# Attention scores on split keys and queries in a one-core encoder layer

## The chip, the cores and the metric

The kernel runs on one core of one Trainium2 chip. The metric is the device time of one execution in microseconds (us); the core has five engines with queues of their own: TensorE (PE, with its weight loads as PEld), VectorE (DVE), ScalarE (ACT), GpSimd (POOL) and SyncE (SP), which issues nearly all DMAs here. Work on different engines is ordered by semaphores alone: an instruction raises one, another engine waits for its count.

## What is computed

One encoder layer on two requests (1024 and 512 tokens, together 1536 columns, D = 1024): a mixer, a cross attention on 256 memory rows for each request, a SwiGLU. The change touches the query projection and the attention alone:

```python
def memory_cross_attention(hn, mem, norm_mem_g, w_q, w_kv, w_xo):
    mn = rmsnorm(mem, norm_mem_g)
    q = (hn @ w_q).reshape(bsz, L, XATTN_HEADS, XATTN_HEAD_DIM)
    k, v = jnp.split(mn @ w_kv, 2, axis=-1)
    s = jnp.einsum("blhd,bmhd->bhlm", q, k) * (XATTN_HEAD_DIM ** -0.5)
    p = jax.nn.softmax(s, axis=-1)
    o = jnp.einsum("bhlm,bmhd->blhd", p, v).reshape(bsz, L, D_MODEL)
    return o @ w_xo
```

with 4 heads of 256 channels.

## The kernel before

Activations lie transposed, channels on partitions: a tile is 128 channels by 1536 tokens, and a block is 512 of these tokens (NB = 3 blocks). Nearly every matmul is a *split product*: each operand is held as a high part (a copy in the type fp32r, made by ACT) and a low part (the residual, made by DVE), and `product` (lines 813 to 818) issues three fp32r matmuls, low by high, high by low, high by high. A weight slot (128 by 1024) is loaded by SP into `WR` (two buffers), copied by ACT to `WHI` (`hi`), and DVE subtracts to `WLO` (`lo`); PE waits for the count `wlo`.

**The q stage** has 8 weight slots; a slot gives one tile of queries, three blocks of 8 products (24 matmuls) each. `first_pair` runs slots 0 and 1 (the row norms are summed on PE in between), a loop runs the other six, block by block. Six PSUM banks go round, so a block waits for the block six before it to be evacuated (`evac`). DVE multiplies a finished block by the row norms `RB` into `QS` (`queries`, lines 2283 to 2295), SP stores a tile of 768 KB to DRAM (`scratch_Q`), and ACT does nothing but `hi` of the coming weight slots, `lo` of which DVE does between the tiles.

**The attention** runs over 12 steps n = 0..11 (head h, block b). For each, SP loads the queries `QL` (512 KB, two buffers) and at a new head the keys `KL`; the scores are plain fp32 matmuls. The engines' orders, per step:

- PE: `turned(n)`, eight transposes of the probabilities `PB`; `scores(n + 2)`, 8 fp32 matmuls of 256 columns, each of which stands in the trace as two instructions; `weighted(n)`, 12 matmuls of 512 columns with the values `VU`.
- ACT (lines 1559 to 1594): the high part of the turned probabilities `PT`, four exponentials `PB` of step n + 2 (`softmax`), the high part of the output `ON` of step n.
- DVE (2298 to 2337): the low part of `PT` (step n), `maxima(n + 2)` (two reductions `smx` and their scaling `snm`), the low part of `ON` (step n), `probs(n + 2)` (reciprocal `sri`, four scalings of `PB`).

ACT waits for DVE's `maxima` before the exponentials, DVE waits for ACT's high parts before each low part, and PE's `weighted(n)` waits for the low part of `PT`. At the end of the attention ACT and DVE also split weight slot 1 of the next stage, xo (`hi`, `lo`), and PE runs a part of its slot 0.

Of the kernel before, what the change touches and what calls it, by code (L numbers as in the profile page):

```python
# [25 lines left out]
P = 128  # L26
# [90 lines left out]
def build(nc, io, scratch):  # L117
# [90 lines left out]
    NT = at("NT", 88, [BLK])  # L208
    QS = at("QS", 66, [2, T])
    XR = at("XR", 66, [2, T])  # L210
    KL = at("KL", 48, [2, 2, M2])
# [3 lines left out]
    QL = at("QL", 80, [2, 2, BLK])  # L215

    def low(name, kb, shape, dt=F32):

        return nc.alloc_sbuf_tensor_at(name, [P] + shape, dt, offset=base + int(kb * K))

    YL = low("YL", 0, [HT, C, NC])
    WO += [low(f"WO{q}", S5B_KB[q], [QUAD, 2, P]) for q in range(1, GROUPS // QUAD)]
# [32 lines left out]
    W_d = nc.dram_tensor("scratch_VW", (P, GROUPS, 2 * (ROW + GP)), F32).ap()  # L255
    K_d = KV_d[0:KT]
    VV_d = [v.rearrange("e p (m d) -> e p m d", d=P) for v in
# [119 lines left out]
    def _(sp):  # L377
# [200 lines left out]
        wo(3, False)  # L578
        def queries(i):
            for par in range(2):  # L580
                weights(SLOT0["q"] + par + 2, par, i)
                sp.wait_ge(evac, RES0["q"] + NB * (par + 1) + 2 * NB * i)
                sp.dma_start(tile_of(Q_d, 2 * i + par), QS[:, par, :]).then_inc(S(f"q_stored{par}"), 16)

        def load_memory(h):

            sp.dma_start(KL[:, h % 2], K_d[2 * h:2 * h + 2].rearrange("e p m -> p e m")
                         ).then_inc(S(f"memory_in{h % 2}"), 16)

# [8 lines left out]
        def load_queries(n):  # L598
            h, b = divmod(n, NB)
            sp.dma_start(QL[:, n % 2], Q_d[2 * h:2 * h + 2, :, blk(b)].rearrange("e p t -> p e t")  # L600
                         ).then_inc(S(f"queries_in{n % 2}"), 16)

        queries(0)

        for par in range(2):
            sp.wait_ge(S(f"kv_stored{par}"), 192)
            sp.wait_ge(S(f"q_stored{par}"), 16)
        for n in range(2):
            load_memory(n)
            load_values(n)  # L610
        sp.wait_ge(S("rms"), 2 * NB)
        for n in range(2):
            load_queries(n)
        with nc.sync.Fori(1, 4) as i:
            queries(i)
        for par in range(2):
            sp.wait_ge(S(f"q_stored{par}"), 64)
        for n in range(2, HEADS * NB):
            h, b = divmod(n, NB)
            sp.wait_ge(S("scores"), 2 * (n - 1))  # L620
            load_queries(n)
            if b == 1 and 1 <= h < HEADS - 1:
                load_memory(h + 1)
# [188 lines left out]
    def _(pe):  # L812
# [261 lines left out]
        first_pair("q", lambda k: (S("hn_lo"), k + 1), 1)  # L1074
        slots("q", 4, K8, xin, first=1)

# [3 lines left out]
        def scores(n):  # L1080
            h, b = divmod(n, NB)
            if n == 1:
                pe.wait_ge(evac, RES0["xo"])
            par, mem = n % 2, slice(b * BLK // T_PROMPT * NMEM, (b * BLK // T_PROMPT + 1) * NMEM)
            pe.wait_ge(S(f"queries_in{par}"), 16 * (n // 2 + 1))
            pe.wait_ge(S(f"memory_in{h % 2}"), 16 * (h // 2 + 1))
# [221 lines left out]
    def _(act):  # L1308
# [246 lines left out]
        split_residual("wo", 1)  # L1555
        hi_pair("q", 0, NB, 1)
        with nc.scalar.Fori(1, 4) as i:
            for par in range(2):
                hi_pair("q", i, NB, par)


        nc.scalar.activation(rcol[:, 0:1], epsc[:], ACT.Exp)
        act.wait_ge(S("q_stored0"), 64)

# [11 lines left out]
        for n in range(HEADS * NB):  # L1576
            h, b = divmod(n, NB)
            if n == HEADS * NB - 2:
                hi(SLOT0["xo"] + 1, RES0["xo"])
            if n:  # L1580
                act.wait_ge(S("att_out"), 2 * n)
            for m in range(2):
                act.wait_ge(S("p_turned"), 2 * n + m + 1)
                if n == m == 0:
                    act.wait_ge(S("q_stored1"), 64)
# [215 lines left out]
    def _(dve):  # L1801
# [480 lines left out]

        def queries(i, par):
            dve.wait_ge(S(f"q_stored{par}"), 16 * i)
            for b in range(NB):
                V.tensor_tensor(QS[:, par, blk(b)], take(RES0["q"] + NB * par + b, i, 2 * NB), RB[:, blk(b)],
                                ALU.mult).then_inc(evac, 1)

        queries(0, 0)
        lo(SLOT0["q"] + 2)  # L2290
        queries(0, 1)
        with V.Fori(1, 4) as i:
            for par in range(2):
                lo(SLOT0["q"] + par + 1, 2 * i)
                queries(i, par)

# [16 lines left out]

        for n in range(2):
            maxima(n)
            probs(n)
        for n in range(HEADS * NB):
# [3 lines left out]
            for m in range(2):  # L2321
                dve.wait_ge(S("pt_hi"), 2 * n + m + 1)
                if n == m == 0:
                    dve.wait_ge(S("q_stored1"), 64)
# [472 lines left out]
```

## Time and profile before

| what | us |
|---|---|
| median of 3 runs (2432.92 to 2438.96) | 2433.53 |
| the profiled execution | 2435.23 |
| its span, first to last instruction | 2433.5 |
| PE busy | 2408.2 (99%) |
| DVE busy | 1642.0 (67%) |
| ACT busy | 771.1 (32%) |
| POOL busy | 256.3 (11%) |
| chain that ended last, PE's share | 93% |
| chain, DVE's and ACT's shares | 3% and 1% |

The granted TensorE clock is at 9 tenths or more in all forty slices of the page (mean 0.999), that is, at the upper of its two levels, 2.4 GHz. A busy share is a mean over stages: the q stage lies at 1060 to 1186 us of the span and the attention at 1186 to 1281 us, and what bounds them is read there.

### The profile page before, as it was taken

Reading aid. Unit: us, or ns where it says so; the run is one execution under the profiler, and the core shown is the slowest. Engines: PE = TensorE matmul, PEld = TensorE weight load, DVE = VectorE, ACT = ScalarE, POOL = GpSimd, SP = SyncE. Lnnn points to the kernel's source line nnn. Section 1 sums busy time; section 2 is a strip of 40 time slices with the busy share of each in tenths; the row PEclk is TensorE's granted clock in tenths of the full one; section 3 lists DMA queues with packets and bytes.
Section 4 is the critical chain, followed back from the end, with each engine's and each line's share of the span. In section 5 each row is a group of like instructions: output and inputs, shape, how many; then the busy total and the mean of one; then the engine's idle time right before and its main releaser. Section 6 shows DMA issues by size and latency. Waiting matters only on the chain.

```text
span 2433.5 us, 34372 instructions
## 1 busy us (share of the span) xinstructions
PE 2408.2 (99%) x12524; PEld 2185.0 (90%) x12524; DVE 1642.0 (67%) x3028; ACT 771.1 (32%) x1277; POOL 256.3 (11%) x263
## 2 busy tenths in 40 slices
PE   8999999999999999999999999999999999999998
PEld 6788887788889888888889999999999999999997
DVE  7735453578883884262474687888888788777776
ACT  6401110322223431130352253433333343333333
POOL 0088860000000220000000000001001000000000
PEclk9999999999999999999999999999999999999999
DMA  7532227742227542213332122233232622222222
GB/s 248 162 135 89 77 80 127 209 126 78 73 86 212 207 186 78 95 50 122 114 113 87 44 70 69 83 102 103 91 106 100 257 79 68 76 76 83 76 76 76
DMA packets 121662, 267.25 MB, mean 110 GB/s; under 512 B 15552, under 2 KB 67264, under 8 KB 121536
## 3 DMA queue, kind: packets, MB, share of 16 engines
q1 hardware_dynamic: 113552, 239.85, 31.0%
q0 software_dynamic: 6688, 22.55, 2.5%
q10 hardware_dynamic: 1296, 3.17, 0.4%
q8 instruction: 80, 1.31, 0.2%
q14 instruction: 46, 0.38, 0.0%
HBM read 200.55 MB, written 67.08 MB: 110 GB/s over the span
## 4 chain that ended last, share of the span: by engine, by line
PE 93%; DVE 3%; ACT 1%; DMA 1%; issue 1%; SPq 0%; DVEq 0%; ACTq 0%
PE bank L816 30%; PE bank L818 30%; PE bank L817 30%; PE bank L1062 1%; ACT PB L1570 1%; DVE ON L1827 1%; DVE PT L1827 1%; PE bank L1057 0%; DVE PB L2311 0%; PE bank L1009 0%; DVE smx L2303 0%; PE bank L1016 0%; DMA scratch_KV<-KVS 0%; DMA MEM<-memT 0%; ACT ON L1310 0%
## 5 line engine op out<-in xcount | busy, mean ns | idle before, releaser
L816 PE MATMUL bank<-XN,WLO 128*128 128x512 f32 x1200 | 468.7, 391 | 0.6 <-issue 0.6
L817 PE MATMUL bank<-XN,WHI 128*128 128x512 f32 x1200 | 467.8, 390 | 0.0
L818 PE MATMUL bank<-XN,WHI 128*128 128x512 f32 x1200 | 467.8, 390 | 0.0
L816 PE MATMUL bank<-XH,EL 128*128 128x384 f32 x1232 | 412.8, 335 | 0.0
L817 PE MATMUL bank<-XL,EH 128*128 128x384 f32 x1232 | 412.2, 335 | 0.0
L818 PE MATMUL bank<-XH,EH 128*128 128x384 f32 x1232 | 412.2, 335 | 0.0
L816 PEld LDWEIGHTS bank<-XN,WLO 128*128 128x128 f32 x1200 | 225.4, 188 | 48.8 <-issue 1.8
L817 PEld LDWEIGHTS bank<-XN,WHI 128*128 128x128 f32 x1200 | 225.4, 188 | 47.1 <-issue 0.5
L818 PEld LDWEIGHTS bank<-XN,WHI 128*128 128x128 f32 x1200 | 225.4, 188 | 46.7
L816 PE MATMUL bank<-AF,EL 128*128 128x384 f32 (+2 forms) x704 | 237.0, 337 | 0.5 <-DVE HR L2465 0.3
L817 PE MATMUL bank<-AF,EH 128*128 128x384 f32 (+2 forms) x704 | 235.9, 335 | 0.0
L818 PE MATMUL bank<-AF,EH 128*128 128x384 f32 (+2 forms) x704 | 235.8, 335 | 0.0
L816 PEld LDWEIGHTS bank<-XH,EL 128*128 128x128 f32 x1232 | 231.4, 188 | 0.3
L817 PEld LDWEIGHTS bank<-XL,EH 128*128 128x128 f32 x1232 | 231.4, 188 | 0.3
L818 PEld LDWEIGHTS bank<-XH,EH 128*128 128x128 f32 x1232 | 231.4, 188 | 0.0
L1310 ACT ACTIVATE EH<-RAW 128x512 fp32r<-128x512 f32 x219 | 137.7, 629 | 253.8 <-PE bank L818 253.8
L1310 ACT ACTIVATE WHI<-WR 128x1024 fp32r<-128x1024 f32 x92 | 97.1, 1056 | 365.2 <-PE bank L818 294.7
L1310 ACT ACTIVATE EH<-SW 128x512 fp32r<-128x512 f32 x176 | 110.6, 629 | 226.7 <-PE bank L818 170.9
L2465 DVE TENSOR_TENSOR HR<-bank,HR 128x384 f32<-128x384 f32 x304 | 158.9, 557 | 32.3 <-PE bank L818 31.5
L1822 DVE TENSOR_TENSOR WLO<-WR,WHI 128x1024 fp32r<-128x1024 f32 x92 | 120.4, 1308 | 80.8 <-ACT WHI L1310 69.0
L2342 DVE TENSOR_TENSOR EL<-SW,EH 128x512 fp32r<-128x512 f32 x176 | 121.6, 691 | 70.3 <-ACT EH L1310 65.4
L2342 DVE TENSOR_TENSOR EL<-RAW,EH 128x512 fp32r<-128x512 f32 x219 | 151.0, 690 | 21.6 <-ACT EH L1310 14.3
(295 smaller groups left out, 3760.7 us busy)
## 6 DMA issues: line engine op xcount, KB each, us to landing
RAW<-W_all SPq DMA_DIRECT2D x131, 512.0 KB, 3.6
WR<-W_all SPq DMA_DIRECT2D x92, 512.0 KB, 4.6
scratch_G<-GS SPq DMA_DIRECT2D x16, 768.0 KB, 3.8
scratch_VW<-TB POOLq DMA_DIRECT2D x16, 544.0 KB, 3.4
XS<-xT SPq DMA_DIRECT2D x8, 768.0 KB, 6.0
scratch_CO<-COS SPq DMA_DIRECT2D x8, 768.0 KB, 5.9
COL<-scratch_CO SPq DMA_DIRECT2D x8, 768.0 KB, 4.3
G2L<-scratch_G SPq DMA_DIRECT2D x8, 768.0 KB, 5.8
```

Of the source, the lines that this page charges most:

```text
L816: pe_mm(out, w[1], x[0], start=first, stop=False, skip_group_check=onto)
L817: pe_mm(out, w[0], x[1], start=False, stop=False, skip_group_check=onto)
L818: return pe_mm(out, w[0], x[0], start=False, stop=last, skip_group_check=onto)
L1062: last = nc.tensor.matmul((o[:, ::-1] if d else o).rearrange("p (s t) -> p s t", t=2), WO[q][:, g, d, :], h, start=False, stop=d == 0 and ...
L1310: return nc.scalar.activation(out, in_, ACT.Copy, scale=scale)
L1570: nc.scalar.activation(PB[:, par, lt, :], PS[2 * par + lt // 2][:, (lt % 2) * NMEM:(lt % 2 + 1) * NMEM], ACT.Exp, scale=SCALE, bias=snm[:, ...
L1822: V.tensor_tensor(WLO[:, par, :], WR[:, par, :], WHI[:, par, :].bitcast(F32), ALU.subtract).then_inc(wlo, 1)
L1827: return V.tensor_tensor(out, full, part.bitcast(F32), ALU.subtract)
L2342: V.tensor_tensor(EL[p][:], src, EH[p][:].bitcast(F32), ALU.subtract).then_inc(S("entry_lo"), 1)
L2465: V.tensor_tensor(h, PS[4 + r][:, 0:HB], h, ALU.add).then_inc(S("down_added"), 1)
```

## The change

- The plain fp32 scores become split products: keys and queries get a high and a low part, `scores` issues 24 fp32r matmuls of 256 columns in place of 16 fp32 instructions.
- The parts are made in the q stage. Of the 8 key tiles (256 KB) each is loaded by SP into `KF`, copied by ACT to `KH`, its residual made by DVE, and both stored. Of the 24 query blocks each is multiplied by DVE into `QF` (one buffer), copied by ACT to `QH`, its residual made by DVE (`QT`), and both parts (256 KB each) stored block by block; `QH` and `QT` have two buffers. ACT does these copies ahead of the `hi` of a later weight slot.
- The loads of the attention double: two parts of queries for a step (512 KB each), two parts of keys for each of the 8 pairs of head and request (256 KB each). The loads of the first steps move to q slots 2 and 7.
- The last q slot runs its three blocks side by side (`last_pair`), so that a part of `XN` is free for a buffer of queries.
- ACT starts the exponentials only when all stores of the queries have landed (before: those of the even tiles; the odd ones a little later), because `PB` now lies where `QF` and `QH` were.
- DVE's order in the attention: `probs(n + 1)` comes directly after the low part of `PT` of step n and ahead of `maxima(n + 2)`; before, `probs(n + 2)` stood at the end of the step, ahead of the low part of `PT` of the next.

The core of the diff:

```diff
         for par in range(2):
-            sp.wait_ge(S(f"q_stored{par}"), 64)
+            sp.wait_ge(S(f"q_stored{par}"), 16 * NB * KT)
...
+            queries_store(j)
...
-        slots("q", 4, K8, xin, first=1)
+        slots("q", 3, K8, xin, first=1)
+        last_pair("q", None)
...
-                    last = nc.tensor.matmul(out, QL[:, par, k, lt * P:(lt + 1) * P], KL[:, h % 2, k, mem],
-                                            start=k == 0, stop=k == 1)
+                    last = product(out, (QL[par][0][:, k, cols], QL[par][1][:, k, cols]),
+                                   (KL[:, u % 2, 0, k, :], KL[:, u % 2, 1, k, :]), k == 0, k == 1)
...
+            copy(KH[:], KF[:]).then_inc(S("x_hi"), 1)
+            for b in range(NB):
+                n = NB * j + b
+                act.wait_ge(evac, RES0["q"] + n + 1)
+                if n >= 2:
+                    act.wait_ge(S(f"q_stored{n % 2}"), 32 * (n // 2))
+                copy(QH[:, n % 2, :], QF[:]).then_inc(S("x_hi"), 1)
+            if j + 1 < KT:
+                hi(SLOT0["q"] + j + 2, RES0["q"] + NB * (j + 1))
         nc.scalar.activation(rcol[:, 0:1], epsc[:], ACT.Exp)
-        act.wait_ge(S("q_stored0"), 64)
+        for par in range(2):
+            act.wait_ge(S(f"q_stored{par}"), 16 * NB * KT)
+            act.wait_ge(S(f"kv_stored{par}"), 192 + 16 * KT)
...
+        def queries(j):
+            dve.wait_ge(S("x_hi"), KT + 4 * j + 1)
+            rest(KT_LO[:], KF[:], KH[:]).then_inc(S("x_lo"), 1)
             for b in range(NB):
+                n = NB * j + b
+                dve.wait_ge(S("x_lo"), KT + 4 * j + b + 1)
+                V.tensor_tensor(QF[:], take(RES0["q"] + n), RB[:, blk(b)], ALU.mult).then_inc(evac, 1)
+                dve.wait_ge(S("x_hi"), KT + 4 * j + b + 2)
+                rest(QT[:, n % 2, :], QF[:], QH[:, n % 2, :]).then_inc(S("x_lo"), 1)
+        for j in range(KT):
+            if j:
+                lo(SLOT0["q"] + j + 1)
+            queries(j)
...
                 rest(PT[:, 1, m, :], PS[4 + m][:], PT[:, 0, m, :]).then_inc(S("pt_staged"), 1)
+            if n + 1 < HEADS * NB:
+                probs(n + 1)
             if n + 2 < HEADS * NB:
                 maxima(n + 2)
...
-            if n + 2 < HEADS * NB:
-                probs(n + 2)
```

## Rows read from the trace of the kernel before

**Rows 1.** Busy time by stretch, q stage: PE, PEld, DVE, ACT, POOL, clock, DMA share, GB/s.

```profile
1060.00:1186.25 126.25, 126.25 (x553) 103.51 (x552) 35.19 (x45) 13.38 (x15) 0.00 (x0) 1.00 0.28 98
```

**Rows 2.** Timeline, one attention step on DVE and ACT: start, us, engine, line, operation.

```profile
1198.51 0.68 DVE L2303 TENSOR_REDUCE smx<-bank 128x2 f32<-128x512 f32 x1
1199.43 0.47 ACT L1570 ACTIVATE PB<-bank,snm 128x256 f32<-128x256 f32 x1 [2.44 <-DVE snm L2304]
1201.24 1.09 ACT L1310 ACTIVATE ON<-bank 128x512 fp32r<-128x512 f32 x2
1201.88 1.29 DVE L1827 TENSOR_TENSOR ON<-bank,ON 128x512 fp32r<-128x512 f32 x2 [1.69 <-ACT ON L1310]
1203.09 0.17 DVE L2309 RECIPROCAL sri<-ssm 128x4 f32<-128x4 f32 x1
1204.35 1.28 DVE L1827 TENSOR_TENSOR PT<-bank,PT 128x512 fp32r<-128x512 f32 x2
```

**Rows 3.** Timeline, the same step on PE: transposes, scores, first matmul of weighted.

```profile
1201.51 1.03 PE L1104 MATMUL bank<-ident,PB 128*128 128x128 f32 x8
1202.38 3.62 PE L1092 MATMUL bank<-KL,QL 128*128 128x256 f32 x16
1205.68 0.55 PE L816 MATMUL bank<-PT,VU 128*128 128x512 f32 x1
```

**Rows 4.** Chain of waits: the first reduction of steps 0 and 9 (start, us).

```profile
1198.59 0.61 DVE smx L2303
...
1262.50 0.61 DVE smx L2303
```

**Rows 5.** Timeline, DVE, ACT and PE where q slot 1 passes into slot 2.

```profile
1081.04 1.89 DVE L2286 TENSOR_TENSOR QS<-bank,RB 128x512 f32<-128x512 f32 x3
1082.84 1.22 DVE L1822 TENSOR_TENSOR WLO<-WR,WHI 128x1024 fp32r<-128x1024 f32 x1
...
1078.19 1.05 ACT L1310 ACTIVATE WHI<-WR 128x1024 fp32r<-128x1024 f32 x1
...
1088.33 0.39 PE L816 MATMUL bank<-XN,WLO 128*128 128x512 f32 x1
```

**Rows 6.** Groups of instructions: copy and residual of 512 columns (busy, mean ns).

```profile
L1310 ACT ACTIVATE EH<-RAW 128x512 fp32r<-128x512 f32 x219 | 137.7, 629 | 253.8 <-PE bank L818 253.8
...
L2342 DVE TENSOR_TENSOR EL<-RAW,EH 128x512 fp32r<-128x512 f32 x219 | 151.0, 690 | 21.6 <-ACT EH L1310 14.3
```

**Rows 7.** DMA issues: count, KB each, median us from issue to landing.

```profile
scratch_Q<-QS SPq DMA_DIRECT2D x8, 768.0 KB, 3.7
...
scratch_KV<-KVS SPq DMA_DIRECT2D x8, 256.0 KB, 4.4
...
yT<-HR SPq DMA_DIRECT2D x8, 224.0 KB, 2.0
```

**Rows 8.** Timeline, DVE and SP where the q stage passes into the attention.

```profile
1186.45 0.69 DVE L2286 TENSOR_TENSOR QS<-bank,RB 128x512 f32<-128x512 f32 x1 [4.75 <-PE bank L818]
1187.32 0.35 SPq L583 DMA_DIRECT2D scratch_Q<-QS  x1
...
1190.63 7.96 SPq L600 DMA_DIRECT2D QL<-scratch_Q  x3
```

**Rows 9.** Timeline, ACT and DVE: weight slot 1 of xo.

```profile
1266.15 1.05 ACT L1310 ACTIVATE WHI<-WR 128x1024 fp32r<-128x1024 f32 x1
...
1268.25 1.22 DVE L1822 TENSOR_TENSOR WLO<-WR,WHI 128x1024 fp32r<-128x1024 f32 x1
```

**Rows 10.** Timeline, PE: two neighbouring split matmuls of 384 columns.

```profile
1266.51 0.34 PE L817 MATMUL bank<-ON,WHI 128*128 128x384 f32 x1
...
1266.68 0.35 PE L818 MATMUL bank<-ON,WHI 128*128 128x384 f32 x1
```

**Rows 11.** Timeline, PE: the first and the last of the kernel's first twelve matmuls.

```profile
8.31 0.77 PE L816 MATMUL bank<-MN,WLO 128*128 128x512 f32 x1 [8.31 <-DVE MN L1955]
...
13.14 0.63 PE L818 MATMUL bank<-MN,WHI 128*128 128x512 f32 x1
```

More of the change, by code:

```diff
@@ L208, in build @@
     NT = at("NT", 88, [BLK])
[L209 removed]
+    QF, QH, QT = at("QF", 64, [BLK]), at("QH", 66, [2, BLK], F32R), at("QT", 70, [2, BLK], F32R)
+    KF, KH, KT_LO = at("KF", 74, [M2]), at("KH", 76, [M2], F32R), at("KT_LO", 78, [M2], F32R)
     XR = at("XR", 66, [2, T])
[L211 removed]
+    KL = at("KL", 48, [2, 2, 2, NMEM], F32R)
     VU = at("VU", 56, [2, 2, 2, 2, P], F32R)
@@ L214, in build @@
     PT = at("PT", 72, [2, 2, BLK], F32R)
-    QL = at("QL", 80, [2, 2, BLK])
+    QL = [[at("QL00", 80, [2, BLK], F32R), at("QL01", 84, [2, BLK], F32R)], [at("QL10", 88, [2, BLK], F32R)]]
     def low(name, kb, shape, dt=F32):
         return nc.alloc_sbuf_tensor_at(name, [P] + shape, dt, offset=base + int(kb * K))
+    QL[1].append(low("QL11", 18, [2, BLK], F32R))
     YL = low("YL", 0, [HT, C, NC])
@@ L255, in build @@
     W_d = nc.dram_tensor("scratch_VW", (P, GROUPS, 2 * (ROW + GP)), F32).ap()
-    K_d = KV_d[0:KT]
+    K_d = [KV_d[0:KT]] + [nc.dram_tensor(f"scratch_K{n}", (KT, P, M2), F32).ap() for n in range(2)]
+    QQ_d = [Q_d, nc.dram_tensor("scratch_QR", (KT, P, T), F32).ap()]
     VV_d = [v.rearrange("e p (m d) -> e p m d", d=P) for v in
@@ L578, in _, with keys_load, keys_store, queries_store @@
         wo(3, False)
[L579 to L588, printed above, removed]
+        def keys_load(j):
+            sp.dma_start(KF[:], K_d[0][j]).then_inc(S("memory_in0"), 16)
+        def keys_store(j):
+            sp.wait_ge(S("x_lo"), KT + 4 * j + 1)
+            for to, part in zip(K_d[1:], (KH, KT_LO)):
+                sp.dma_start(to[j], part[:].bitcast(F32)).then_inc(S(f"kv_stored{j % 2}"), 16)
+        def queries_store(j):
+            for b in range(NB):
+                n = NB * j + b
+                sp.wait_ge(S("x_lo"), KT + 4 * j + b + 2)
+                for to, part in zip(QQ_d, (QH, QT)):
+                    sp.dma_start(to[j][:, blk(b)], part[:, n % 2, :].bitcast(F32)
+                                 ).then_inc(S(f"q_stored{n % 2}"), 16)
+        def load_keys(u):
+            h, m = u // 2, slice(u % 2 * NMEM, (u % 2 + 1) * NMEM)
+            for part in range(2):
+                sp.dma_start(KL[:, u % 2, part].bitcast(F32),
+                             K_d[1 + part][2 * h:2 * h + 2, :, m].rearrange("e p m -> p e m")
+                             ).then_inc(S(f"memory_in{u % 2}"), 16)
         def load_values(u):
@@ L599, in load_queries @@
             h, b = divmod(n, NB)
-            sp.dma_start(QL[:, n % 2], Q_d[2 * h:2 * h + 2, :, blk(b)].rearrange("e p t -> p e t")
-                         ).then_inc(S(f"queries_in{n % 2}"), 16)
-        queries(0)
+            for part in range(2):
+                sp.dma_start(QL[n % 2][part][:].bitcast(F32),
+                             QQ_d[part][2 * h:2 * h + 2, :, blk(b)].rearrange("e p t -> p e t")
+                             ).then_inc(S(f"queries_in{n % 2}"), 16)
+        sp.wait_ge(evac, RES0["q"])
         for par in range(2):
             sp.wait_ge(S(f"kv_stored{par}"), 192)
[L607 to L615, printed above, removed]
+        keys_load(0)
+        for j in range(KT):
+            weights(SLOT0["q"] + j + 2, j % 2)
+            keys_store(j)
+            if j + 1 < KT:
+                keys_load(j + 1)
+            if j == 2:
+                for u in range(2):
+                    load_values(u)
+                for par in range(2):
+                    sp.wait_ge(S(f"q_stored{par}"), 96)
+                sp.wait_ge(S("rms"), 2 * NB)
+                load_queries(0)
+            if j == KT - 1:
+                for par in range(2):
+                    sp.wait_ge(S(f"kv_stored{par}"), 192 + 16 * KT)
+                for u in range(2):
+                    load_keys(u)
+                sp.wait_ge(S("xn_free"), KT + 4)
+                load_queries(1)
+            queries_store(j)
         for par in range(2):
-            sp.wait_ge(S(f"q_stored{par}"), 64)
+            sp.wait_ge(S(f"q_stored{par}"), 16 * NB * KT)
         for n in range(2, HEADS * NB):
@@ L621, in _ @@
             load_queries(n)
-            if b == 1 and 1 <= h < HEADS - 1:
-                load_memory(h + 1)
+            if n - 2 in LAST_ROUND[:-2]:
+                load_keys(LAST_ROUND.index(n - 2) + 2)
             if n - 4 in LAST_ROUND[:-2]:
@@ L1555, in _ @@
         split_residual("wo", 1)
[L1556 to L1559, printed above, removed]
+        for j in range(KT):
+            act.wait_ge(S("memory_in0"), 16 * (j + 1))
+            if j:
+                act.wait_ge(S(f"kv_stored{(j - 1) % 2}"), 192 + 32 * ((j - 1) // 2 + 1))
+            copy(KH[:], KF[:]).then_inc(S("x_hi"), 1)
+            for b in range(NB):
+                n = NB * j + b
[3 more added lines that the diff above has]
+                copy(QH[:, n % 2, :], QF[:]).then_inc(S("x_hi"), 1)
+            if j + 1 < KT:
+                hi(SLOT0["q"] + j + 2, RES0["q"] + NB * (j + 1))
         nc.scalar.activation(rcol[:, 0:1], epsc[:], ACT.Exp)
-        act.wait_ge(S("q_stored0"), 64)
+        for par in range(2):
+            act.wait_ge(S(f"q_stored{par}"), 16 * NB * KT)
+            act.wait_ge(S(f"kv_stored{par}"), 192 + 16 * KT)
         def softmax(n):
@@ L2280, in _ @@
         residual("wo", 1, True)
-        def queries(i, par):
-            dve.wait_ge(S(f"q_stored{par}"), 16 * i)
+        def queries(j):
+            dve.wait_ge(S("x_hi"), KT + 4 * j + 1)
+            rest(KT_LO[:], KF[:], KH[:]).then_inc(S("x_lo"), 1)
             for b in range(NB):
[L2286 to L2295, printed above, removed]
+                n = NB * j + b
+                dve.wait_ge(S("x_lo"), KT + 4 * j + b + 1)
+                V.tensor_tensor(QF[:], take(RES0["q"] + n), RB[:, blk(b)], ALU.mult).then_inc(evac, 1)
+                dve.wait_ge(S("x_hi"), KT + 4 * j + b + 2)
+                rest(QT[:, n % 2, :], QF[:], QH[:, n % 2, :]).then_inc(S("x_lo"), 1)
+        for j in range(KT):
+            if j:
+                lo(SLOT0["q"] + j + 1)
+            queries(j)
         def maxima(n):
@@ L2312, in probs @@
                                 ).then_inc(S("probs"), 1)
-        for n in range(2):
-            maxima(n)
-            probs(n)
+        maxima(0)
+        probs(0)
+        maxima(1)
         for n in range(HEADS * NB):
```

11 lines of the change are left out of this document (4 added, 7 removed).

## Prediction

> **What bounds the kernel now.** I read the table of busy time by stretch first. In the q stage PE works in all 126.25 us while DVE works 35.2 and ACT 13.4 [rows 1]: PE sets that stage, and there is room for more splitting, as long as no PE wait comes of it. Then the timeline and the chain of waits over the attention. There the chain runs through DVE and ACT, although PE looks as busy as ever. One step is a closed ring [rows 2]: first reduction at 1198.51, first exponential at 1199.43 (0.92 later), high part of ON at 1201.24 (1.81, four exponentials), its low part at 1201.88 (0.64), reciprocal at 1203.09 (1.21), low part of PT at 1204.35 (1.26, reciprocal and four scalings), and the next reduction 1.20 later: 7.04 us. DVE's only gap in it, 1.69 us, waits for ACT. PE's step holds the transposes (1201.51), the scores (16 instructions in 3.62 us, 0.217 apart) and `weighted` from 1205.68 to the next transposes, one ring later at 1208.55, at most 2.87 [rows 3]: it is nearly full too, but no DVE or ACT piece of the ring waits for it. From step 0 to step 9 the reduction moves by 63.91 us, 7.10 a step [rows 4]; the steps whose output is cut in four pieces are the longer ones.
>
> **The scores.** 24 fp32r matmuls of 256 columns replace 16 instructions of 0.217. The trace shows no fp32r matmul of 256 columns. Transposes of 128 columns, each with a weight load of its own, come 1.03/8 = 0.13 apart at most [rows 3], split matmuls of 384 columns 0.17 apart [rows 10]. Most likely is a value near two thirds of the latter, 0.115: 2.8 us a step, 0.8 less than now; from both sides it is 2.6 (half the fp32 pace, 0.109) to 4.1 us. PE's step becomes about 1.0 + 2.8 + 2.8 = 6.6 us. But the ring does not hold the scores.
>
> **The new order of DVE.** `probs` moves from ahead of PT's low part to behind it. The ring then reads: PT low 1.20, scaling 1.26, reduction 0.92, exponentials 1.81, ON high 0.64, ON low 1.21, again 7.04 us [rows 2]. The six terms are the same, only turned round, because DVE still goes through all of them in order and ACT still waits for the reduction ahead of ON's high part. PE now has over 0.4 us to spare in it. So the steps 0 to 9 gain nothing: 0 us, and 7.10 a step stays. Below that it can't go while this ring holds; above, only if PE's step passes 7.04.
>
> **The q stage.** A block now costs a multiplication 0.69 [rows 8], a copy 0.63 and a residual 0.69 [rows 6], one after the other through the single `QF`, with some 0.04 for each hand-over: 2.13 us, three of them and the key tile some 8 of a slot's 16.3 us (three blocks of 5.44, the distance of two multiplications, 4.75 + 0.69 [rows 8]; a matmul 5.44/24 = 0.227). In most slots PE covers this. Not at the start. There `RB` is ready only at 1081.04, when slot 0 has long been waiting. Now `hi` of slot 2 is done by 1079.24, `lo` at 1082.84, and slot 2 starts at 1088.33 without a wait [rows 5]. In the change this `hi` stands in ACT's queue behind the three copies of slot 0: key residual until 1081.77, block 0 until 1083.90, block 1 until 1086.03, the multiplication of block 2 until 1086.76. Its copy needs the buffer of block 0, so the stores of block 0. These are issued 0.15 and 0.55 us after its residual (1083.86). For their landing, a 224 KB store took 2.0, a 256 KB one in the crowded first stage 4.4, and 768 KB 3.7 [rows 7], 3.31 the last time, in a quiet stage [rows 8]. I take 2.9 for the pair from the first issue, near the quiet end: 1086.95. Copy 0.67, `hi` 1.05, `lo` 1.23 [rows 5, 6] give 1089.9, and PE stands 1.6 us behind it. Bounds: 1.4 (no wait for the store) to 3.4 (4.4 from the second issue). Later slots have over 6 us of slack for the same chain. Eight key tiles (one copy and one residual each) are in these sums; their loads and stores, and the double stores of queries on SP's queue, put off the weight load of slot j + 2 to some 3 us after slot j - 1 ends, still 13 us before its copy can start: 0.
>
> **The start of the attention.** Now the last block is multiplied at 1186.45 [rows 8] and the reduction of step 0's loop stands at 1198.51 [rows 2], 12.06 later. In the change the last slot's three blocks end side by side, 0.68 apart (three matmuls of 0.227). Counted from the last: the first of them goes in at -1.36, three passes of 2.13 end at 5.05, or 5.2 with a short wait for the first one's store. Only then go the last two stores, 0.15 + 2.9: 8.2. ACT's exponentials wait for exactly these. From there rows 2 give: exponentials of step 0, 1.81 and 0.12 for the last sum, scaling 1.26, reduction 0.92, exponentials of step 1 1.81, PT high 0.64, PT low 1.20, scaling 1.26: 9.0, so the same reduction stands at 17.2. That is 5.2 us later. Before, the odd tiles' stores were hidden behind the first two softmaxes; this cover is gone. Bounds: landings of 2.0 and 4.4 from the second issue give 16.6 and 21.0, so 4.5 to 9.0 us. The queries of step 2, also released at 8.2, are there by about 13 and needed at 13 to 17: no term.
>
> The Trainium skill, DMA: Bandwidth & Descriptors, section "Anatomy of one DMA", puts a DMA at about 2.0 us plus its bytes at 436 GB/s, fitted on GpSimd's path; the 224 KB store (2.0 us here) is quicker than the 2.5 that this gives, and by it, as an estimate, a pair would take 3.2 and the sum grow by 0.6 us. The rows decide.
>
> **The end of the attention.** `lo` of xo's slot 1 waited for the scaling of step 11 and began at 1268.25, though ACT's part was done at 1267.20 [rows 9]. With the scaling behind PT's low part it begins at 1267.24, and all after it (PT's low part, `weighted(10)`, then PE without a gap) is 1.0 us sooner: -1.0, with 0 as the other bound. The scaling of step 11 then lies under `weighted(10)`.
>
> **Sum.** 1.6 + 0 + 5.2 - 1.0 = +5.8 us (4.8 to 11.4 by the bounds). The profiled execution took 2435.23, of which 1.7 lies outside the span: 2441.0. It stands 1.7 above the median of the runs, 2433.53, so for the median I say 2439.3.
>
> **Rivals.** *The array falls to half pace.* PE now pauses from the end of `scores(1)` (6.4) to the first transposes (11.4), 5 us; before it never did there. The only longer pause is the kernel's start, 8.31 us, and the twelve matmuls behind it come (13.14 - 8.31)/11 = 0.44 apart [rows 11], the pace of 1.2 GHz, against 0.227 in the q stage. Half pace from the transposes on for those 5 us puts the scores of step 2 at 18.4 and holds the second reduction and ON by 0.8 to 1.0 us: 2440.3; were it to last through whole steps (13 us in place of 7.1), 6 us for each. Against it: the pause is shorter than the one shown. The Trainium skill, TensorE: Matmul & The Clock Gate, section "Why this matters for your kernels", has the rule that idle gaps of PE between bursts send it back to the half clock; by that rule this case holds, and no pause of 5 us in the trace tries it.
>
> *PE is the bound after all.* Its step is full to 0.1 us now [rows 3], and it could be that the ring only fits by chance. Then nine steps gain 0.5 to 0.7 each: 2439.3 - 5.4 = 2433.9. Against it: no DVE or ACT piece waits for PE.
>
> *Slower, by the pace of the split scores.* If each 256-column matmul is held by its weight load, they cost up to 0.17 [rows 10]: 4.1 us, PE's step 7.9, and with ten steps 0.8 over the ring, +8: 2447. It decides from 0.13 on, where PE's step passes 7.04. Against it: transposes with half the columns and a load each run at 0.13 or less.
>
> *Loads come late.* In steps 6 and 9 the queues bring 2 MB in 7.04 us, some 300 GB/s. Two buffers give a load over 10 us, and only these two steps are at risk: +2 to +4, 2442.
>
> **How the numbers follow.** A measurement of this kernel can tell about 0.3%, 7.3 us, from no change: the borders are 2426.2 and 2440.8. Chances: forecast 0.62 (of it 0.20 above the border, since both landings may be long), half pace 0.12 (half of it above), PE the bound 0.10 (0.03 below the lower border, if the start is shorter too), weight loads 0.09, late loads 0.07 (0.06 above). Faster 0.03, same 0.56, slower 0.41. The range runs from PE as the bound, 2434, to the forecast's upper bound with most of the rivals above it, 2448; 2439.3 + 5.6 = 2444.9 is the forecast's own upper end.
>
> **What would show it.** Right: PE idle some 1.6 us ahead of q slot 2, released by `lo`; ACT's first exponential some 8 us behind the last query block, released by a store; the reduction of step 0 to that of step 9 again 64 us; PE with gaps in each step. Wrong: a ring shorter than 7.0, which would say that I misread what waits for what; scores above 3.2 us a step; a first exponential within 4 us of the q stage; matmuls 0.4 apart in step 0.

## The result and the profile after

The changed kernel takes 2440.34 us (median of 14 runs, 2438.80 to 2445.31); the kernel before, in the same job, 2433.40 (14 runs). The ratio is 1.0029 with an interval of 1.0022 to 1.0036: 6.9 us slower. The interval leaves out 1, and the difference lies just inside the 0.3% that the prediction took as its border. The prediction said 2439.3 and a range of 2434 to 2448.

The profiled executions stand 5.9 us apart (2441.15 against 2435.23) and their spans 5.7 (2439.2 against 2433.5); all that follows accounts for these. That the medians stand 6.9 apart comes from where each profiled execution lies: that of before 1.8 above its median, that of after 0.8. The first view is the page of after, busy time by engine. (The chain that ended last has the shares of before: PE 93%, DVE 3%, ACT 1%.)

```profile
PE 2404.5 (99%) x12620; PEld 2183.3 (90%) x12620; DVE 1659.6 (68%) x3060; ACT 789.8 (32%) x1309; POOL 256.6 (11%) x263
```

PE has 3.7 us less work (2408.2 before) and the kernel is longer. The waits of PE from the q stage to the attention's end (engine, operation waiting, what ended the wait: sum, times, longest) show where the idle time went:

```profile
PE bank L1138 <- DVE PB L2354: 5.2, 1, 5.2
PE bank L848 <- DVE PT L1869: 3.7, 8, 1.4
PE bank L848 <- DVE WLO L1864: 1.6, 1, 1.6
PE bank L848 <- DVE QF L2331: 0.9, 1, 0.9
```

The third line is q slot 2, the fourth and the first are the start of the attention, and the second is PE waiting a little in most steps, where before it hardly waited at all (1.5 us in the same stretch, in two waits). The same places in the timeline (start, us, engine, line, operation; in brackets the idle time before it and what ended it), q slot 2 first:

```profile
1086.51 0.63 ACT L1344 ACTIVATE QH<-QF 128x512 fp32r<-128x512 f32 x1 [1.87 <-DMA scratch_QR<-QT]
1087.05 1.04 ACT L1344 ACTIVATE WHI<-WR 128x1024 fp32r<-128x1024 f32 x1
...
1088.12 1.23 DVE L1864 TENSOR_TENSOR WLO<-WR,WHI 128x1024 fp32r<-128x1024 f32 x1 [0.25 <-ACT WHI L1344]
...
1089.48 0.49 PE L848 MATMUL bank<-XN,WLO 128*128 128x512 f32 x1 [1.58 <-DVE WLO L1864]
...
1188.56 0.33 SPq L598 DMA_DIRECT2D scratch_Q<-QH  x1
...
1192.12 0.63 ACT L1344 ACTIVATE QH<-QF 128x512 fp32r<-128x512 f32 x1 [2.19 <-DMA scratch_QR<-QT]
...
1193.86 0.43 SPq L598 DMA_DIRECT2D scratch_QR<-QT  x1
...
1196.33 0.47 ACT L1614 ACTIVATE PB<-bank,snm 128x256 f32<-128x256 f32 x1 [2.07 <-issue]
...
1199.71 1.97 PE L1138 MATMUL bank<-ident,PB 128*128 128x128 f32 x8 [5.18 <-DVE PB L2354]
...
1205.40 0.68 DVE L2346 TENSOR_REDUCE smx<-bank 128x2 f32<-128x512 f32 x1
...
1276.58 0.50 PE L848 MATMUL bank<-PT,VU 128*128 128x512 f32 x1 [1.36 <-DVE PT L1869]
```

At 1086.51 ACT's third query copy waits for a store, the split of the weights stands behind it, and PE behind that. At 1192.12 it waits for a store once more; the first exponential comes at 1196.33, when the last store has landed ("issue": a semaphore that the trace does not tie to an instruction; SP, which waits for the same stores, issues its next load at 1196.23), and the reduction of step 0's loop at 1205.40, where before it stood at 1198.51 [rows 2]. The last row is `weighted(10)`, from which PE runs on without such gaps. Then the chain of waits, the first reductions of steps 0 and 9, which answer to [rows 4]:

```profile
1205.48 0.61 DVE smx L2346
...
1269.37 0.61 DVE smx L2346
```

63.89 us for nine steps, as before (63.91): 7.10 a step. In that stretch PE is busy for 61.40 us; before it was busy for all of it but 0.06.

### The profile page after: what moved, and what is told of

Same layout as the page of the kernel before. It is cut to its first block, busy times and chain, and to the rows that moved or that the text cites. A ratio compares the mean times of both kernels' runs of the same rounds, so it can differ in the third digit from the quotient of the medians.

```text
span 2439.2 us, 34673 instructions
## 1 busy us (share of the span) xinstructions
PE 2404.5 (99%) x12620; PEld 2183.3 (90%) x12620; DVE 1659.6 (68%) x3060; ACT 789.8 (32%) x1309; POOL 256.6 (11%) x263
## 4 chain that ended last, share of the span: by engine, by line
PE 93%; DVE 3%; ACT 1%; DMA 1%; issue 1%; SPq 0%; DVEq 0%; ACTq 0%
PE bank L848 30%; PE bank L850 30%; PE bank L849 30%; PE bank L1094 1%; ACT PB L1614 1%; DVE PT L1869 1%; DVE PB L2354 1%; PE bank L1089 0%; DVE ON L1869 0%; DVE smx L2346 0%; DMA WK<-scratch_VW 0%; PE bank L1041 0%; DMA scratch_QR<-QT 0%; DMA scratch_KV<-KVS 0%; ACT ON L1344 0%
```

## The experiments

All times are medians; ratios are against the kernel before, measured in the same job (2433.78, 2433.89 and 2433.80 in the three jobs).

### The two starts

**e1: the weights ahead of the queries.** The split of q slot 2's weights moves ahead of slot 0's query blocks, on ACT and on DVE.

```diff
+        hi(SLOT0["q"] + 2, RES0["q"] + NB)
         for j in range(KT):
...
-            if j + 1 < KT:
+            if 0 < j < KT - 1:
                 hi(SLOT0["q"] + j + 2, RES0["q"] + NB * (j + 1))
...
+        lo(SLOT0["q"] + 2)
         for j in range(KT):
-            if j:
+            if j > 1:
                 lo(SLOT0["q"] + j + 1)
             queries(j)
```

> Only the split of q weight slot 2 is moved ahead of the key and query copies of slot 0, on ScalarE and on VectorE; all else is the changed kernel, which took 6.9 us more than the kernel before. Theory (the wait of 1.6 us ahead of slot 2 is the split's place in the queue): PE's gap ahead of slot 2 is gone, 1.6 us off, so about +5.3 us against the kernel before. Rival (PE would meet another wait there, an evacuation or a store): the gap changes its releaser and the time stays at +6.9.

Measured: 2438.63, ratio 1.0019 (1.0010 to 1.0028), 4.9 us over before and 2.1 below the 6.9 of the change. The two intervals overlap a little, so the waits of the trace carry the argument. The waits of PE over the same stretch:

```profile
PE bank L1138 <- DVE PB L2356: 4.6, 1, 4.6
PE bank L848 <- DVE PT L1870: 3.6, 8, 1.3
PE bank L848 <- DVE QF L2332: 0.9, 1, 0.9
```

The wait for `WLO` is gone and the others stay, the first of them 0.6 shorter. The stall at slot 2 was the queue's doing and cost about what its wait shows.

**e2: own buffers for the last three query blocks.** In the last q slot `QH` and `QT` go to buffers (`QH2`, `QT2`) that nothing else holds, so neither the third copy nor the first exponentials wait for a store of that slot (352 and 320 count all stores but those). SP's loads of the queries from step 2 on wait no longer for these stores either.

```diff
-                for to, part in zip(QQ_d, (QH, QT)):
-                    sp.dma_start(to[j][:, blk(b)], part[:, n % 2, :].bitcast(F32)
+                for to, part in zip(QQ_d, (QH2[:, b], QT2[:, b]) if j == KT - 1 else (QH[:, n % 2], QT[:, n % 2])):
+                    sp.dma_start(to[j][:, blk(b)], part.bitcast(F32)
...
-            act.wait_ge(S(f"q_stored{par}"), 16 * NB * KT)
+            act.wait_ge(S(f"q_stored{par}"), (352, 320)[par])
```

> The last q slot's query parts get buffers of their own (in XN's low tiles 2 and 3, free by then), so that the exponentials need not wait for the last stores, nor the third block's copy for the first one's store. Theory (the attention starts late because of the stores): the first exponential comes right behind the first reduction, some 2.6 us sooner counted from the last query block (8.6 now), so about 2.6 us off: +4.3 against the kernel before. Rival (the queries of step 2 or PE's half pace come next and hold the first reduction in the loop): less than 1 us off, +6 or more.

Measured: 2438.57, ratio 1.0021 (1.0012 to 1.0030), 2.1 below the change. Its profiled execution lies well above its median (2444.27), so only distances within it are read:

```profile
1191.20 0.63 ACT L1348 ACTIVATE QH<-QF 128x512 fp32r<-128x512 f32 x1 [12.86 <-DVE QF L2340]
...
1195.42 0.63 ACT L1348 ACTIVATE QH<-QF 128x512 fp32r<-128x512 f32 x1 [1.48 <-DVE QF L2340]
1196.07 1.28 ACT L1610 ACT_TABLE_LOAD   x1
...
1197.70 0.47 ACT L1620 ACTIVATE PB<-bank,snm 128x256 f32<-128x256 f32 x1
```

From the first copy to the first exponential it is 6.50 us, 9.15 in the change (1187.18 to 1196.33): 2.65 less. No store stands between, only ACT's table load, which had lain under the stores, and DVE's first maxima, done at about the same time. But then PE waits 1.2 us for the queries of step 2, which are still loading, and step 0 takes 8.8 us in this execution. Part of what the buffers give is eaten by the next late thing. Two of PE's waits from the q stage to the attention's end, and the busy time by stretch behind the first of them (the column after the engines is the granted clock):

```profile
PE bank L852 <- DVE WLO L1873: 3.4, 1, 3.4
...
PE bank L852 <- DMA QL<-scratch_QR: 1.2, 1, 1.2
```

```profile
1090.00:1093.00 3.00, 2.37 (x6) 1.91 (x7) 2.27 (x4) 0.63 (x1) 0.00 (x0) 0.50 1.02 303
```

They show why this execution is so long, and it is not the new buffers. Ahead of q slot 2, which e2 leaves as in the change, the first pair of stores took 5.0 us from its first issue (1082.65 to the third copy at 1087.67) where it took 3.2 in the change, and PE waited 3.4 us for `WLO`. Behind that wait the granted clock stood at 0.50, and 14 matmuls came 0.43 apart in place of 0.227. Against the change, that is 1.8 us more of waiting and 2.9 of slow matmuls, 4.7 of the 5.7 us above the median. So the stall at slot 2 has a dear form too, in an execution where the store lands late; whether the other long executions (2445.31 of the change) are of this kind, no trace shows.

**e8 and e12: the last slot block by block.** Both run the last q slot in turn as the other seven, so that only one block is left at its end; e8 leaves the load of step 1's queries ahead of the last block's two stores on SP, e12 puts it behind them.

```diff
-        slots("q", 3, K8, xin, first=1)
-        last_pair("q", None)
+        slots("q", 4, K8, xin, first=1)
...
                 n = NB * j + b
+                if n == NB * KT - 1:
+                    sp.wait_ge(evac, RES0["xo"])
+                    load_queries(1)
```

In e12 these two lines stand behind the loop over `queries_store`.

> The last q slot runs its blocks one after another, as the kernel before does; the second buffer of queries is loaded only when the last block is evacuated. Theory (three blocks that end together put 2 times 2.1 us of splitting, and a wait for a store, behind the last matmul): the last stores land 4 us sooner and the first exponential comes some 5 us behind the last query block instead of 8.6: 3 to 3.5 us off, about +3.6 against the kernel before. Rival (the late load of the queries of step 1 holds its scores): the gain is used up there, +6 or more.

> As the run with the last q slot's blocks in turn, which gained nothing, but the last block's two stores are issued ahead of the load of queries of step 1 (1 MB), not behind it. Theory (there the stores lay behind the load on the same queue): the last stores land 3 us after their block and the first exponential comes some 5 us behind the last multiplication, not 7.9; the scores of step 1 then wait for the late load, so 1 to 2 us of the 3 are left: about +5.3 against the kernel before. Rival (the stores are slow for another reason): the first exponential stays 7 us or more behind, +6.9.

Measured: e8 2440.67, ratio 1.0029 (1.0018 to 1.0041); e12 2441.44, ratio 1.0033 (1.0021 to 1.0045). Both miss their expectations by 2 to 3 us: neither is quicker than the change. The timeline of e8, DMA issues on SP's queue and the first exponential:

```profile
1188.43 0.37 SPq L623 DMA_DIRECT2D QL<-scratch_Q  x1
1188.85 0.47 SPq L623 DMA_DIRECT2D QL<-scratch_QR  x1
...
1190.20 0.43 SPq L601 DMA_DIRECT2D scratch_QR<-QT  x1
...
1195.57 0.47 ACT L1614 ACTIVATE PB<-bank,snm 128x256 f32<-128x256 f32 x1 [4.99 <-issue]
```

and the same of e12, with the first instruction of `scores(1)` on PE:

```profile
1190.14 0.43 SPq L598 DMA_DIRECT2D scratch_QR<-QT  x1
1190.62 0.46 SPq L620 DMA_DIRECT2D QL<-scratch_Q  x1
...
1193.02 0.47 ACT L1613 ACTIVATE PB<-bank,snm 128x256 f32<-128x256 f32 x1 [2.47 <-issue]
...
1196.09 0.55 PE L848 MATMUL bank<-KL,QL 128*128 128x256 f32 x1 [5.66 <-issue]
```

Behind 1 MB of loads the store of 256 KB and the exponential that waits for it need 5.4 us from the store's issue (1190.20 to 1195.57); in front of them 2.9 (1190.14 to 1193.02), as in the change 2.5 (1193.86 to 1196.33). But the 2.5 us that e12 gains go to PE, which waits 5.66 us ahead of `scores(1)` (again "issue"; by the kernel's order the load of the queries of step 1, issued at 1190.62, is the last thing that this place waits for), so that the reduction of step 0's loop stands at 1205.83, as late as in the change. So in these two runs the start is bounded by two things of about the same length: the stores that free `PB`'s place, and the loads of the next queries. Moving one behind the other exchanges them.

### The ring

**e3: DVE's order of before.** Only the order in the attention goes back: `probs(n + 2)` at the end of the step.

```diff
-            if n + 1 < HEADS * NB:
-                probs(n + 1)
             if n + 2 < HEADS * NB:
                 maxima(n + 2)
...
                 last.then_inc(S("o_lo"), 1)
+            if n + 2 < HEADS * NB:
+                probs(n + 2)
```

> VectorE's order in the attention is that of the kernel before (scaling of step n + 2 at the end of the step); the split scores and the q stage stay changed. Theory (the ring is the same six pieces in either order; only the end gains): steps 0 to 9 take 64 us as before, the end is 1.0 us later: +7.9 against the kernel before. Rival (the new order shortens a step): each step over 0.2 us longer, +9 or more.

Measured: 2442.36, ratio 1.0039 (1.0025 to 1.0052), 1.6 over the change, which five runs do not set clear of it. The trace is the better witness: the eight steps after step 0 take 7.10 each in this order too; step 0 takes 7.65, 0.6 more, the stretch from the first reduction of all to that of step 0's loop 0.5 less, and `weighted(10)` begins 1.0 later behind the reduction of step 9 than in the change. The new order is worth its 1.0 at the end, and nothing a step.

**e4: plain scores.** The scores are plain fp32 matmuls of the high parts, all else as in the change.

```diff
-                    last = product(out, (QL[par][0][:, k, cols], QL[par][1][:, k, cols]),
-                                   (KL[:, u % 2, 0, k, :], KL[:, u % 2, 1, k, :]), k == 0, k == 1)
+                    last = nc.tensor.matmul(out, QL[par][0][:, k, cols].bitcast(F32),
+                                            KL[:, u % 2, 0, k, :].bitcast(F32), start=k == 0, stop=k == 1)
```

> The scores are plain fp32 matmuls again, of the high parts alone (the low parts' products are left out); loads, splits and order stay changed. Theory (the ring does not hold the scores): PE's step grows by 0.6 us to about 7.1 to 7.2, just at the ring's mean of 7.10, so 0 to 1 us more: +7 to +8 against the kernel before. Rival (PE bounds the steps and the split scores are worth their 0.6 us in each): +6 more, about +13.

Measured: 2441.10, ratio 1.0031 (1.0019 to 1.0043), as the change. The nine steps (1204.27 to 1268.21, the view of busy time by stretch) have a PE without a gap, and still last what they last with the split scores, 7.10 each:

```profile
1204.27:1268.21 63.94, 63.94 (x327) 55.34 (x326) 47.60 (x124) 35.71 (x114) 0.00 (x0) 1.00 0.69 225
```

**e6: one product of three.** The scores keep the product of the high parts alone.

```diff
-                    last = product(out, (QL[par][0][:, k, cols], QL[par][1][:, k, cols]),
-                                   (KL[:, u % 2, 0, k, :], KL[:, u % 2, 1, k, :]), k == 0, k == 1)
+                    last = nc.tensor.matmul(out, QL[par][0][:, k, cols], KL[:, u % 2, 0, k, :],
+                                            start=k == 0, stop=k == 1)
```

> The scores are one fp32r matmul each in place of three (the two products with low parts are left out); all else as changed. Theory (PE has room in the ring): PE's step falls to 4.7 us and the steps stay at 7.10: 0 off, +6.9 against the kernel before. Rival (PE bounds the steps): up to 1.9 us off a step, -10 us or more.

Measured: 2442.36, ratio 1.0035 (1.0021 to 1.0048). The same stretch:

```profile
1205.63:1270.43 64.80, 48.88 (x256) 40.69 (x255) 47.80 (x125) 35.63 (x114) 0.00 (x0) 0.92 0.69 222
```

A fifth of PE's work is gone (61.40 us in the change), PE stands idle, and a step takes 7.14 (7.68 in step 0). Had PE bounded the steps, this would have been some 10 us quicker. It is 1.5 us slower than the change by the medians and 1.2 by the profiled executions, and the trace shows these 1.2: 0.3 from a longer landing ahead of the third query copy, 0.6 in step 0 and 0.3 in steps 2 and 8. In step 0 the cause is the clock: behind a pause of 6.9 us it is granted at 0.50 until `weighted(0)` is nearly through, whose matmuls go 0.43 apart, and ON's high part waits 0.7 us for them. So the half pace can hold the ring when it lasts into `weighted`.

**e5: the maxima ahead of the scaling.** Two calls of DVE's step change places: PT's low part, `maxima(n + 2)`, then `probs(n + 1)`.

```diff
-            if n + 1 < HEADS * NB:
-                probs(n + 1)
             if n + 2 < HEADS * NB:
                 maxima(n + 2)
+            if n + 1 < HEADS * NB:
+                probs(n + 1)
```

> The changed kernel with two of VectorE's pieces exchanged: the reduction of step n + 2 directly behind PT's low part, the scaling of step n + 1 behind it, where VectorE waits 1.69 us for ScalarE anyway. Theory (the scaling, 1.26 us, is a part of the ring only by its place): the ring falls from 7.04 to 5.8 us, and PE bounds the step at 1.0 + 2.9 + 2.7 = 6.6: 0.4 to 0.5 us off a step, 4 to 5 us in all, about +2.4 against the kernel before. Rival (the steps are held by something else): 64 us from step 0 to 9 as before, +6.9.

Measured: 2435.21, ratio 1.0005 (0.9996 to 1.0014), 5.6 below the change. Reductions move from 1204.29 to 1262.84, 6.51 a step. Two of the waits of the steps (1206 to 1262), and the busy time by stretch:

```profile
...
DVE smx L2346 <- PE bank L850: 3.5, 9, 0.6
ACT ON L1344 <- PE bank L850: 2.7, 9, 0.3
```

```profile
1212.00:1262.00 50.00, 50.00 (x338) 45.64 (x338) 42.07 (x107) 33.19 (x102) 0.00 (x0) 1.00 0.74 244
```

Now PE has no gap, and DVE's maxima wait for PE: the bound has changed engines. ACT's exponentials wait for the reductions, and nothing in the step waits for the scaling before the next transposes. So the scaling (1.26) leaves the ring and lies in DVE's wait for ACT, which [rows 2] show as 1.69 us.

**e10 and e11: each half without the other.** e10 is the kernel before with the same exchange (plain scores, nothing split); e11 is e5 with the scores of e6, so that PE can't bound.

> The kernel before, with plain fp32 scores and its q stage, but with the reduction of step n + 2 and then the scaling of step n + 1 behind PT's low part. Theory (with the ring at 5.8 PE's own 7.1 us a step, scores 3.5, come next): the steps stay near 7.1 us, only the end gains 1.0: -1 us. Rival (the exchange alone gives the gain, without split scores): steps of 6.5 us, -5 to -6 us.

> The changed kernel with the reduction ahead of the scaling and with one fp32r matmul for each score (the products with low parts left out), so that PE needs 4.7 us a step. Theory (the ring without the scaling is 0.92 + 1.81 + 0.64 + 1.21 + 1.20 = 5.78): 5.8 to 5.9 us a step, 1.2 us off in each against 7.10: about -4 against the kernel before. Rival (VectorE's own work with its hand-overs bounds the step): 6.3 or more.

Measured: e10 2431.99, ratio 0.9992 (0.9983 to 1.0001); e11 2429.65, ratio 0.9985 (0.9976 to 0.9994). The reductions of steps 1 and 9 in e10's timeline, with PE's busy time between them below it:

```profile
1201.12 0.69 DVE L2303 TENSOR_REDUCE smx<-bank 128x2 f32<-128x512 f32 x1
...
1257.73 0.69 DVE L2303 TENSOR_REDUCE smx<-bank 128x2 f32<-128x512 f32 x1
```

```profile
1201.12:1257.73 56.61, 56.61 (x289) 49.02 (x288) 44.42 (x112) 33.25 (x102) 0.00 (x0) 1.00 0.41 129
```

That is 7.08 a step with a full PE: the exchange alone gains next to nothing in a step, as the plain scores hold it. The steps also show which of the two bounds them: from step 1 on they are all alike in e10 (7.07 to 7.10), while in the kernel before, as in the change, every third one is longer (7.04, 7.04, 7.22), the one whose output DVE takes in four pieces. Most of what e10 gains in all, 1.8 us, is found in two waits for PT's low part, 1.5 us together, that PE has before and not in e10. In e11 the same rows, from step 2 to step 9:

```profile
1216.59 0.68 DVE L2346 TENSOR_REDUCE smx<-bank 128x2 f32<-128x512 f32 x1
...
1257.37 0.68 DVE L2346 TENSOR_REDUCE smx<-bank 128x2 f32<-128x512 f32 x1
```

5.83 a step: the ring without the scaling. From [rows 2] it is 7.04 - 1.26 = 5.78. So a step has four bounds, one under the other: 7.10 (the ring with the scaling in it), 7.08 (PE with plain scores), 6.5 (PE with split scores) and 5.8 (the ring without the scaling). The change took away the second and left the first.

### The half pace

**e7: PE kept at work.** Fourteen split products whose result nobody uses fill PE's pause between `scores(1)` and the first transposes.

```diff
         scores(1)
+        pe.wait_ge(wlo, SLOT0["xo"] + 1)
+        for i in range(14):
+            product(PS[6][:, 0:NMEM], wts(0, 0), (XN[:, 0, KT - 1, 0:NMEM], XN[:, 1, KT - 1, 0:NMEM]), True, True)
```

> 14 split products into an unused bank are added on PE behind the scores of step 1, where PE pauses 5.2 us. Theory (the half pace after the pause lies beside the softmax of step 0 and costs nothing): the transposes and scores of step 2 run at full pace (0.12 apart, not 0.21), the clock column shows no fall, and the time stays within 0.5 us: +6.9. Rival (the half pace holds the first steps): 1 us off or more.

In the change the clock did fall, as busy time by stretch shows (the column after the engines is the granted clock, 1.00 being 2.4 GHz and .50 the lower level, 1.2):

```profile
1196.00:1199.00 3.00, 0.00 (x0) 0.00 (x0) 0.67 (x3) 1.94 (x8) 0.00 (x0) 0.63 0.48 128
1199.00:1202.00 3.00, 2.29 (x10) 2.15 (x11) 2.18 (x7) 1.51 (x7) 0.00 (x0) 0.50 1.05 403
1202.00:1205.00 3.00, 3.00 (x21) 3.00 (x21) 2.03 (x6) 1.39 (x4) 0.00 (x0) 0.74 0.97 349
1205.00:1208.00 3.00, 3.00 (x17) 2.54 (x16) 2.01 (x6) 1.68 (x7) 0.00 (x0) 1.00 0.36 74
```

Measured for e7: 2441.14, ratio 1.0030 (1.0017 to 1.0042), the time expected, but not for the reason expected. Its timeline on PE:

```profile
1197.85 1.04 PE L1138 MATMUL bank<-ident,PB 128*128 128x128 f32 x8
1201.00 0.58 PE L848 MATMUL bank<-KL,QL 128*128 128x256 f32 x1 [2.11 <-DMA QL<-scratch_QR]
1201.38 0.42 PE L849 MATMUL bank<-KL,QL 128*128 128x256 f32 x1
1201.60 0.42 PE L850 MATMUL bank<-KL,QL 128*128 128x256 f32 x1
```

The transposes ran at full pace, 1.04 us for eight where the change needed 1.97. Then PE waited 2.11 us for the queries of step 2, and the scores behind that wait ran 0.21 to 0.22 apart, at half pace again. The reduction of step 0's loop waited 0.6 us for these scores, and step 0 took 8.07 (1203.97 to 1212.04). So e7 does not settle what the half pace costs the change; it shows that the late queries follow directly behind, and that the two together can cost a step about 1 us.

### The parts together

**e9:** e1, e2 and e5 in one kernel.

> Three edits of the runs before together: q weight slot 2 split first, own buffers for the last query parts, the reduction ahead of the scaling. They act in different places (ahead of q slot 2, ahead of the first exponential, in the steps), so by the theory their gains add: measured against the kernel before, the changed kernel stood at +6.9 and the three at +4.8, +4.8 and +1.3, so 6.9 - 2.1 - 2.1 - 5.6 = -2.9 us: about 2431. Rival (two of them share a gain, since PE bounds the steps anyway): -1 to +1.

Measured: 2430.53, ratio 0.9988 (0.9979 to 0.9997): 3.3 us quicker than the kernel before (2.9 expected) and, each taken against its own job, 10.2 than the change. So the three gains add. The waits of PE over the stretch of the first list of waits:

```profile
PE bank L1142 <- DVE PB L2369: 2.5, 1, 2.5
PE bank L852 <- DMA QL<-scratch_QR: 1.3, 1, 1.3
PE bank L852 <- DVE QF L2341: 0.9, 1, 0.9
```

The reductions move 6.50 a step (1199.15 to 1257.68), and what is left at the start are these three waits, one of them for the load of the queries.

## Why the prediction was right

**The sum** was 5.8 for the profiled execution, and it is 5.9. The 1.0 us that the median misses (2440.34 against 2439.3) is the offset of 1.7 that I took from before and that is 0.8 here. It was one execution against a median, and 13 of the 14 runs of after alone lie between 2438.8 and 2442.1. That the two sums lie within 0.1 is luck in part. The change's own terms come to 6.2 as measured (1.6 at q slot 2, 5.6 at the start, -1.0 at the end), and 0.4 is given back ahead of q slot 2, where the profiled execution of after stood sooner and no term of the sum says why. The 6.9 of the medians stands nearer to 6.2 than to 5.8. The bounds were also added up wrongly: with the 0 that I allowed for the end they run to +12.4, not +11.4.

**q slot 2**: 1.6 forecast; 1.58 waited, 2.1 gained by e1. The store's landing was put at 1086.95; the copy went off at 1086.51, 0.4 sooner. But that bought nothing, because PE too was ready 0.4 sooner: at 1087.90 (1089.48 less the wait), where slot 2 began at 1088.33 before [rows 5]. Two differences of 0.4 cancel here. The first hides a miss: the stores were issued 0.7 sooner than I had them (1083.28), and the pair took 3.2 us to land, not 2.9.

**The start** was the term that was mis-sized: 5.2 forecast. The last block of queries is there at about 1187.75 (the first at 1186.4 and two more, three matmuls of 0.227 apart each), so step 0's reduction stands 17.65 behind it against 17.2 forecast, and 12.06 before: +5.6. The two terms in it: from the first exponential to that reduction 9.07 (9.0 forecast), and ahead of it 8.6 (8.2). Of the landings, the first pair, for which the third copy waits, took 3.6 us from its first issue (1188.56 to the end of its wait at 1192.12), where 2.9 was taken; the last pair 2.8 (1193.50 to 1196.33). The value near the quiet end held for the last and not for the first.

The Trainium skill, DMA: Bandwidth & Descriptors, section "Anatomy of one DMA", gave as an estimate 3.2 for a pair and a sum 0.6 higher. The trace agrees on average: the pair ahead of q slot 2 took 3.2, and the two here, 3.6 and 2.8, lie on either side of it. The sum by that estimate, 6.4, lies nearer to the 6.2 of the measured terms than my 5.8.

**The ring**: 0 forecast, 63.89 against 63.91. The reason holds too: e3 turns the order back, e4 fills PE up, e6 empties it, and the step stays at 7.10 to 7.14 each time (step 0 apart). What I wrote of it was too narrow in one place: "below that it can't go while this ring holds" is true, but the ring holds only by the place of the scaling, and e5 takes it out with two lines. *PE is the bound after all* fell with e6, though not by much: PE with plain scores needs 7.08 (e10), 0.02 below the ring. It was fuller than I read it: the next transposes began not at 1208.55, one ring later, but at 1208.62, so PE had no gap at all in that step.

**The split scores**: 0.115 apart forecast, 0.12 measured in a step at full clock:

```profile
1229.43 0.28 PE L849 MATMUL bank<-KL,QL 128*128 128x256 f32 x1
1229.55 0.28 PE L850 MATMUL bank<-KL,QL 128*128 128x256 f32 x1
```

24 of them are 2.9 us (2.8 forecast) and far from the 0.17 of the rival that the weight loads hold them. It stays below that rival's point of decision, 0.13.

**The end**: -1.0 forecast. `weighted(10)` begins 7.21 after the reduction of step 9 (1276.58 against 1269.37), 8.22 before (1270.72 against 1262.50 [rows 4]): -1.01.

**The sum of the parts as measured**: the last block is there 1.3 later (1187.75 against 1186.45 [rows 8]: the 1.6 of q slot 2 and the 0.4 given back, with 0.1 more on the way), then 5.6, 0.0 and -1.0: 5.9, the difference of the profiled executions.

**The half pace** came, in a case to which I gave 0.12, and at the place it named: after a pause of 5.18 us the eight transposes took 1.97 in place of 1.03 [rows 3], and the first ten of the 24 scores of step 2 went 0.21 apart. Its price did not: the first reduction of step 0's loop was not held, and step 0 took 7.04 (1205.40 to 1212.44). The slow scores ended at 1205.3, and `weighted(0)` behind them at 1208.1, just when ACT was through the exponentials that come ahead of ON (ON's high part began at 1208.14). That was close: in e6, where the slow stretch lasts longer, the same place cost 0.6. I had counted the half pace through all 24 scores, some 1.3 us too much for the other 14 (14 x 0.09). The Trainium skill, TensorE: Matmul & The Clock Gate, section "Why this matters for your kernels", has the rule on idle gaps; the trace agrees (0.50 behind the gap). That it cost nothing in this step is for the ring to say, not for the clock. In the q stage, where PE is the bound, the same fall cost e2's profiled execution 2.9 us; the rival placed it at the start of the attention alone.

**Late loads** were there too (0.7 to 5.7 us of waiting in e2, e7, e8, e9 and e12), only at the start and not in steps 6 and 9, and only once something else there had become quicker. I had written "no term" for the queries of step 2. In the change that holds by little: the scores began without a wait at 1201.42, 4.8 us after the second of the two loads was issued (1196.64). In e7 the same load let PE go 6.5 us after its issue (1194.53 to 1201.00), which in the change would have been too late.

## What to carry to other kernels

An engine that is busy without a gap need not be the bound: ask which piece of the closed ring waits for it, and look for pieces that sit in the ring only by their place in an engine's order, where another place would lay them under a wait of that engine. Two bounds of the same height must both go before either pays: split scores alone gained 0.0 us a step and the exchange alone 0.03 (7.10 to 7.08), together 0.6. Where a stage ends by storing and the next begins by loading on one queue, the store that frees a buffer and the load that feeds the next step are a pair: here putting one ahead of the other only exchanged the waits (e8, e12), and buffers of their own for the last stores took 2.1 us off (e2).

## What the runs showed of the hardware

A store of 256 KB that stood behind two loads (1 MB) on SP's queue let its waiter go 5.4 us after its issue (e8), and 2.5 to 2.9 us where no load stood ahead of it (the change, e12). Two such stores behind each other took 2.8 to 3.6 us from the first issue in the change, and 5.0 once (e2).

PE's granted clock fell to 0.50 in a pause of 5.18 us (the change), and behind it fp32r matmuls of 256 columns went 0.21 apart in place of 0.12; in e7 a wait of 2.11 us behind eight transposes was followed by the same 0.21. In e2 it stood at 0.50 behind a wait of 3.37 us, and matmuls of 512 columns went 0.43 apart in place of 0.227; in e6 likewise, behind a pause of 6.9 us.
